# Mixture-of-experts blocks sized by rank: 192, 160 and 128 rows in place of 192 for all

## The diff under test

The experts are ranked by their counts on DVE (`order`: the number of experts with a greater key; the key is 16 x count + 15 - expert, and expert 0, whose weights are loaded before the routing is known, gets a key that puts it at rank 0). Ranks 0 to 4 get a block of 192 places, 5 to 11 one of 160, and 12 to 15 one of 128. What exceeds its block goes to extra blocks of 128 places, of which there is always at least one. With the counts above rank 0 is expert 0 (145), ranks 1 to 4 have 203, 177, 163 and 162, ranks 5 to 11 157 down to 124, and ranks 12 to 15 124 down to 108; the 11 tokens over 192 make one extra block. That is 17 blocks again: 5 of 192, 7 of 160 and 5 of 128.

They run in this order: 192, 128, 192, 128, 192, 128 (one loop of three rounds with two blocks in its body), 192, 192 (a loop of two rounds), seven of 160 (a loop), then the extra block of 128 (a loop), and a last one of 128 behind it. They are called blocks 0 to 16 below. A block of 128 has no second part in down (24 products of 512 columns in place of 40), no copy of `he_h` for it, and no additions on DVE; ACT copies its output and writes it by two DMAs of 64 rows. Blocks of 160 keep all 40 products. Rows that are never written and might be read are zeroed by 11 more DMAs on POOL.

```diff
-CAP = TOK
-ROUNDS = CAP // BN
-EXTRA = 2 * TOK // (BN + 1)
+MID = 160
+XB = P
+XROUNDS = (TOK - XB) // XB
+EXTRA = 16
 MAXB = NE + EXTRA
+YROWS = NE * BN + EXTRA * XB
...
+            def block_weights(before, at):
+                e = sp.value_load(tab[0:1, at], min_val=0, max_val=NE - 1)
+                slices(bass.ds(e, 1), SLOTS * before)
+            with sp.Fori(0, 3) as c:
+                block_weights(2 * c, bass.ds(c + 12, 1))
+                block_weights(2 * c + 1, bass.ds(c + 1, 1))
+            block_weights(6, slice(4, 5))
+            with sp.Fori(0, 7) as c:
+                block_weights(c + 7, bass.ds(c + 5, 1))
+            with sp.Fori(NE - 1, last_block) as i:
+                block_weights(i - 1, bass.ds(i + 1, 1))
+            before_last = sp.value_load(nblk[0:1, 2:3], min_val=NE - 1, max_val=NE + EXTRA - 2)
+            block_weights(before_last, slice(NE - 1, NE))
...
-            gp.dma_start(ys_d[NE * BN:MAXB * BN].rearrange("(p a) (b n) -> p (a b) n", p=64, n=256),
-                         zf[0:64].unsqueeze(1).to_broadcast([64, EXTRA * BN // 64 * 4, 256])).then_inc(S["ys_zero"], 16)
+            gp.dma_start(ys_d[NE * BN:YROWS].rearrange("(p a) (b n) -> p (a b) n", p=64, n=256),
+                         zf[0:64].unsqueeze(1).to_broadcast([64, EXTRA * XB // 64 * 4, 256])).then_inc(S["ys_zero"], 16)
+            main_rows = ys_d[0:NE * BN].rearrange("(b n) (c m) -> n b c m", n=BN, m=256)
+            for ranks, n in ((slice(5, 12), MID), (slice(12, NE), P)):
+                for r in range(ranks.start, ranks.stop):
+                    gp.dma_start(main_rows[n:BN, r], zf[0:BN - n].unsqueeze(1).to_broadcast([BN - n, 4, 256])).then_inc(S["ys_zero"], 16)
...
-            with gp.Fori(1, n_blocks) as i:
+            n_blocks = gp.value_load(nblk[0:1, 0:1], min_val=NE + 1, max_val=NE + EXTRA)
+            last_block = gp.value_load(nblk[0:1, 1:2], min_val=NE, max_val=NE + EXTRA - 1)
+
+            def block_rows(i, at, n):
...
+            with gp.Fori(0, 3) as c:
+                block_rows(2 * c + 1, bass.ds(c + 12, 1), XB)
+                block_rows(2 * c + 2, bass.ds(c + 1, 1), BN)
+            block_rows(7, slice(4, 5), BN)
+            with gp.Fori(0, 7) as c:
+                block_rows(c + 8, bass.ds(c + 5, 1), MID)
+            with gp.Fori(NE - 1, last_block) as i:
+                block_rows(i, bass.ds(i + 1, 1), XB)
+            block_rows(last_block, slice(NE - 1, NE), XB)
...
+                if rest:
+                    for m in range(2):
+                        act.wait_ge(S["down_ps"], 4 * i + m + 1)
+                        a.copy(OUT[:, 512 * m:512 * m + 512], B[4 + m][:, :]).then_inc(S["out_main"], 1)
+                    for m in range(2):
+                        if m == 0:
+                            act.wait_ge(S["down_ps"], 4 * i + 3)
+                        else:
+                            act.wait_ge(S["w_used"], SLOTS * i + SLOTS)
+                        a.copy(OUT_REST[0:rest, 512 * m:512 * m + 512], B[6 + m][REST:REST + rest, :]).then_inc(S["rest_sb"], 1)
+                    act.wait_ge(S["out_main"], 2 * i + 2)
+                    act.dma_start(ys_d[bass.ds(first_row, P)], OUT).then_inc(S["out_d"], 16)
+                    act.wait_ge(S["out_sb"], i + 2)
+                    act.dma_start(ys_d[bass.ds(first_row + P, rest)], OUT_REST[0:rest]).then_inc(S["out_d"], 16)
+                else:
+                    act.wait_ge(S["down_ps"], 4 * i + 1)
+                    a.copy(OUT[:, 0:512], B[4][:, :]).then_inc(S["out_main"], 2)
+                    act.wait_ge(S["w_used"], SLOTS * i + SLOTS)
+                    a.copy(OUT[:, 512:1024], B[5][:, :]).then_inc(S["out_sb"], 1)
+                    act.wait_ge(S["out_main"], 2 * i + 2)
+                    act.wait_ge(S["out_sb"], i + 2)
+                    for m in range(2):
+                        act.dma_start(ys_d[bass.ds(first_row + REST * m, REST)], OUT[REST * m:REST * m + REST]).then_inc(S["out_d"], 16)
+
+                    act.sem_inc(S["he_rest"], KE)
+                    act.sem_inc(S["rest_sb"], 2)
...
+            with act.Fori(0, 3) as c:
+                block_on_act(2 * c, BN * c, BN, XB)
+                block_on_act(2 * c + 1, BN * c + 12 * BN, XB, BN)
+            with act.Fori(0, 2) as c:
+                block_on_act(c + 6, BN * c + 3 * BN, BN, BN)
+            with act.Fori(0, 7) as c:
+                block_on_act(c + 8, BN * c + 5 * BN, MID, MID)
+            with act.Fori(NE - 1, last_block) as i:
+                block_on_act(i, XB * i + NE * BN - (NE - 1) * XB, XB, XB)
+            block_on_act(last_block, (NE - 1) * BN, XB, 0)
...
+            def products(o, w_h, w_l, k, n, first, last):
+                x = x_hl[:, k].rearrange("p r n -> p (r n)") if n == BN else x_hl[:, k, :, 0:n]
+                both = o[:, 0:2 * n] if n == BN else o[:, 0:2 * n].rearrange("p (r n) -> p r n", r=2)
+                T.matmul(both, w_h, x, start=first, stop=False)
+                return T.matmul(o[:, 0:n], w_l, x_hl[:, k, 0, 0:n], start=False, stop=last)
...
-                        if f == KE - 1:
-                            last.then_inc(S["down_ps"], 1)
-                    for n in range(2):
-                        o = B[6 + n][:, :]
-                        w_h, w_l = w_hi[8 + f][:, 512 * n:512 * n + 512], w_lo[8 + f][:, 512 * n:512 * n + 512]
+                        if f == KE - 1 and (rest or m == 0):
+                            last.then_inc(S["down_ps"], 1 if rest else 4)
+                    for m in range(2) if rest else ():
+                        o = B[6 + m][:, :]
+                        w_h, w_l = w_hi[8 + f][:, 512 * m:512 * m + 512], w_lo[8 + f][:, 512 * m:512 * m + 512]
...
+            key, order, room, start = (rt[:, 3, NE * n:NE * n + NE] for n in range(4))
+            low_half = rt[:, 3, 4 * NE:5 * NE]
+            pairs = rt[:, 13:15].rearrange("p a b -> p (a b)")[:, 0:NE * NE].rearrange("p (e f) -> p e f", e=NE)
+            lk(v.scalar_tensor_tensor(out=key, in0=cnt, scalar=float(NE), in1=ebase[:, :], op0=ALU.mult, op1=ALU.add))
+            lk(tt(pairs, key.unsqueeze(1).to_broadcast([P, NE, NE]), key.unsqueeze(2).to_broadcast([P, NE, NE]), ALU.is_gt))
+            lk(v.tensor_reduce(order, pairs, AX.X, ALU.add))
+
+            lk(v.tensor_scalar(room, order, 4.5, -32.0, ALU.is_gt, ALU.mult))
+            lk(v.tensor_scalar(low_half, order, 11.5, -32.0, ALU.is_gt, ALU.mult))
+            lk(v.scalar_tensor_tensor(out=room, in0=room, scalar=float(BN), in1=low_half, op0=ALU.add, op1=ALU.add))
+            lk(v.tensor_scalar(start, order, float(BN), None, ALU.mult))
+            lk(tt(key, cnt, room, ALU.subtract))
...
+            at_rank = rt[0:1, 11:13].rearrange("p a b -> p (a b)")[:, 0:NE * NE].rearrange("p (b e) -> p b e", b=NE)
+            each = lambda x: x.unsqueeze(1).to_broadcast([1, NE, NE])
+            lk(v.tensor_scalar(shift[0:1, 0:2], cum[0:1, NE - 1:NE].to_broadcast([1, 2]), 1.0, None, ALU.max))
+            lk(v.tensor_scalar(total[:, 0:1], shift[0:1, 0:1], float(NE), None, ALU.add))
+            lk(v.tensor_scalar(total[:, 1:2], shift[0:1, 0:1], float(NE - 1), None, ALU.add))
+            lk(v.tensor_scalar(total[:, 2:3], shift[0:1, 0:1], float(NE - 2), None, ALU.add))
+            lk(tt(at_rank, each(order[0:1]), blocks[0:1, 0:NE].unsqueeze(2).to_broadcast([1, NE, NE]), ALU.is_equal))
+            lk(tt(at_rank, at_rank, each(etab[:, :]), ALU.mult))
+            lk(v.tensor_reduce(b64[:, 0:NE], at_rank, AX.X, ALU.add))
```

More of the change, by code:

```diff
@@ L48 @@
 TWO_PI_LO = 2 * math.pi - TWO_PI_HI - TWO_PI_MID
-assert CAP % BN == 0 and L * SQ == P and 2 * REST == P
+assert max((2 * TOK - k * (BN + 1)) // XB + k for k in range(2, 5)) == EXTRA and L * SQ == P and 2 * REST == P
 def hybrid_step(nc, x_prompt, x_sample, c_prompt, c_sample, state_re, state_im, w_ada, b_ada, g_mix, g_ffn,
@@ L1200, in block_on_pe @@
                             at = 2 * P * k + P * o
-                            last = products(B[2 * m + o], w_hi[n][:, at:at + P], w_lo[n][:, at:at + P], 4 * kh + k,
+                            last = products(B[2 * m + o], w_hi[s][:, at:at + P], w_lo[s][:, at:at + P], 4 * kh + k, n,
                                             kh == 0 and k == 0, kh == 1 and k == KD // 2 - 1)
@@ L1640, in _ @@
             v.tensor_copy(lists[:, :, :], list_f).then_inc(S["list_sb"], 1)
-            lk(v.scalar_tensor_tensor(out=pos, in0=blk, scalar=float(BN), in1=pos, op0=ALU.mult, op1=ALU.add))
             lk(v.tensor_copy(lst[:, :, :].rearrange("p k t -> p (k t)"), pos))
```

210 lines of the change are left out of this document (105 added, 105 removed).

## The program it belongs to

```python
for e in range(N_EXPERTS):                       # 16 experts, D_EXPERT = 512
    he = jax.nn.silu(h @ w_gate[e]) * (h @ w_up[e])
    y = y + gate[:, e:e + 1] * (he @ w_down[e]).astype(F32)
```

## Baseline

| | |
|---|---|
| Median of 3 runs (lowest to highest) | 1046.88 us (1046.54 to 1048.63) |
| The profiled execution's own time | 1046.79 us |
| Its span in the trace | 1045.1 us |
| PE, DVE, ACT busy | 93%, 71%, 49% of the span |
| Products of gate and up | L1188 and L1189, 1088 of each: 17 blocks of 64 pairs |
| Start of the first block on PE | 497.70 us |
| Start of the last block on PE | 959.65 us |
| Bytes moved by DMA | 221.10 MB, mean 212 GB/s |

### One profiled run, no edit

One profiled execution on the slowest core, in us unless ns is written; L12 is line 12 of the kernel. 1 busy time (PEld: TensorE's weight loads), 2 busy tenths in 40 slices (PEclk: granted clock), 3 DMA queues, 4 the chain that ended last, 5 costly groups with the idle time before them and its releaser, 6 DMA issues.

```text
span 1045.1 us, 16501 instructions
## 1 busy us (share of the span) xinstructions
PE 968.2 (93%) x5644; PEld 797.3 (76%) x5644; DVE 745.8 (71%) x1339; ACT 516.3 (49%) x846; POOL 136.8 (13%) x175
## 2 busy tenths in 40 slices
PE   4799999999999999962999999999999999999775
PEld 3355787566678788852999999999999999999732
DVE  4499134987735555567778888888888888889448
ACT  6431234211136333251576777667666767776323
POOL 7000003222401000000101111110011010110061
PEclk9899999999999999975899999999999999999978
DMA  9901495453567961181688888888898888887086
GB/s 303 386 37 46 130 104 107 151 175 125 198 219 288 205 166 53 45 302 31 194 279 276 275 259 263 269 268 278 280 287 280 275 278 278 258 274 245 31 283 259
DMA packets 134476, 221.10 MB, mean 212 GB/s; under 512 B 12028, under 2 KB 90568, under 8 KB 134424
## 3 DMA queue, kind: packets, MB, share of 16 engines
q1 hardware_dynamic: 116344, 161.46, 50.2%
q0 software_dynamic: 10080, 32.66, 11.0%
q10 hardware_dynamic: 8016, 26.49, 6.7%
HBM read 182.76 MB, written 36.61 MB: 210 GB/s over the span
## 4 chain that ended last, share of the span: by engine, by line
PE 85%; DVE 4%; DMA 4%; SPq 3%; ACT 2%; issue 1%; POOL 0%; ACTq 0%; DVEq 0%; POOLq 0%
PE bank L1188 21%; PE bank L1189 9%; PE bank L935 6%; PE bank L969 6%; PE bank L1128 3%; PE bank L1130 3%; PE bank L1129 3%; PE bank L1214 3%; PE bank L1216 3%; PE bank L1215 3%; PE bank L1222 3%; PE bank L1223 3%; DVE arena L1255 3%; PE bank L1068 2%; PE bank L1178 2%; DMA arena<-in_w_ada_dram 2%
## 5 line engine op out<-in xcount | busy, mean ns | idle before, releaser
L1188 PE MATMUL bank<-x_hl,w_hi 128*128 128x384 f32 x1088 | 313.1, 361 | 2.1 <-DVE x_hl L1255 2.1
L1255 DVE TENSOR_TENSOR w_lo<-w_raw,w_hi 128x1024 fp32r<-128x1024 f32 x204 | 243.3, 1220 | 66.7 <-ACT w_hi L761 66.6
L1189 PE MATMUL bank<-x_hl,w_lo 128*128 128x192 f32 x1088 | 273.5, 251 | 0.0
L1189 PEld LDWEIGHTS bank<-x_hl,w_lo 128*128 128x128 f32 x1088 | 209.3, 192 | 0.6
L1188 PEld LDWEIGHTS bank<-x_hl,w_hi 128*128 128x128 f32 x1088 | 205.7, 189 | 3.0 <-issue 2.4
L761 ACT CAST w_hi<-w_raw 128x1024 fp32r<-128x1024 f32 x204 | 203.7, 1052 | 2.5 <-DVE arena L1255 1.8
L1255 DVE TENSOR_TENSOR arena<-arena 128x512 f32<-128x512 f32 (+10 forms) x265 | 129.2, 490 | 25.2 <-ACT arena L727 16.6
L1255 DVE TENSOR_TENSOR arena<-bank,arena 128x512 f32<-128x512 f32 (+1 forms) x70 | 45.6, 681 | 58.7 <-PE bank L1130 33.9
L1672 DVE TENSOR_REDUCE arena<-bank 128x192 f32<-128x384 f32 x136 | 69.1, 550 | 9.8 <-PE bank L1189 9.7
L935 PE MATMUL bank<-arena 128*128 128x384 f32 x192 | 64.7, 501 | 3.2 <-ACT arena L606 3.2
L969 PE MATMUL bank<-arena 128*128 128x384 f32 x192 | 64.4, 490 | 1.1 <-ACT arena L659 1.1
(11 more groups left out here) (309 smaller groups left out, 1531.5 us busy)
## 6 DMA issues: line engine op xcount, KB each, us to landing
w_raw<-in_w_gate_dram SPq DMA_DIRECT2D x68, 512.0 KB, 5.9
w_raw<-in_w_up_dram SPq DMA_DIRECT2D x68, 512.0 KB, 4.7
w_raw<-in_w_down_dram SPq DMA_DIRECT2D x68, 512.0 KB, 4.3
...
expert_rows<-arena POOLq DMA_DIRECT2D x1, 8448.0 KB, 50.0
...
```

The lines of the kernel that those rows point to most:

```text
L1188: T.matmul(o[:, 0:2 * BN], w_h, x_hl[:, k].rearrange("p r n -> p (r n)"), start=first, stop=False)
L1189: return T.matmul(o[:, 0:BN], w_l, x_hl[:, k, 0], start=False, stop=last)
L1255: return v.tensor_tensor(o, a, b, op)
```

## Timing with the edit

The kernel now needs 3.4% less time.

The changed kernel takes 1011.38 us (median of 4 runs, 1009.76 to 1013.42) against 1046.71 (4 runs, 1044.61 to 1048.63) for the kernel before, timed beside it: ratio 0.9664, 95% interval 0.9638 to 0.969. It is 35 us faster. The forecast was 1005 with a range of 996 to 1019, so the direction and the size of the gain came out and the point was 6.4 us too low.

The account below looks back on a forecast made before the run. PE was taken as the bound (28.7 us a block), DVE with ACT close behind (28.6). Blocks -46.0, routing +3.8, last output -0.4 and restarts +1.0 sum to -41.6 us: 1005 us, range 996 to 1019.

Parts of the forecast that it names:

- The floor: In PE's product pairs, the narrow product is held at 0.110 us by the next weight load; pairs 0.257 and 0.231 us.
- The table loads: On ACT, two loads of 1.28 us leave most blocks; DVE with ACT falls from 27.4 to 25.6 us in blocks of 160.
- the turn of rows: On PE, the turn's second half has 64 rows in place of 96, saving 0.2 us per block of 160.
- The wait of 1.1 us: In blocks of 128, PE waits 1.1 us for DVE's last `he_l`, which ends 18.7 us into the block.
- The 1.0 us kept for restarts: Added for PE's restarts after its four waits and for entering new loops: 1.0 us (0 to 6).
- the rest behind the last block: At the end, the last output no longer waits for DVE's addition: -0.4 us (0 to -0.8).
- A: On PE, no load floor: pairs shrink with their columns; 995 us in all; chance 8%.
- B: DVE with ACT stays the limit, missing table loads bring nothing; blocks of 160 take 27.4 us, total 1017; chance 12%.
- C: DMA limited to 275 GB/s: blocks 1 to 15 save 14.6 us and not 39, total 1028; chance 7%.
- D: Long loop bodies are loaded again when jumped back over; 1009 to 1023 us in all; chance 5%.
- E: Waits in blocks of 128 halve PE's clock through the block behind; falls in all four give 1109 us; chance 4%.
- F: Routing gives more than one extra block or a rank in the wrong place; each block 22 us more; chance 2%.

Follow-up runs that it names:

- low64: Changed kernel with the low-weight product of each pair streaming 64 of 160 columns in the blocks of 160; 1012.94 us, ratio 0.966 to the kernel before.
- high256: Changed kernel with the high-weight product streaming 256 of 320 columns in 7 of 8 pairs in blocks of 160; 1002.34 us, ratio 0.9561 to the kernel before.
- tables_back: Changed kernel with an Exp ahead of ACT's three later loops, so each round loads two tables again; 1022.13 us, ratio 0.9764 to the kernel before.
- turn_full: Changed kernel with PE turning 96 rows in every half, also for smaller blocks; 1010.97 us, ratio 0.9653 to the kernel before.
- best_two: Changed kernel with 96 rows in every turn and a silu ahead of ACT's first loop; 1011.17 us, ratio 0.966 to the kernel before.
- after_again: The changed kernel run again unedited; 1011.84 us, ratio 0.9668 to the kernel before.

## Afterwards

### Why the prediction was right, and where it was off

**The start and the last blocks.** The first block started 3.8 us later as predicted, partly by luck. From the counts to `lists` DVE took 3.1 us more (3.0 predicted), to `nblk` 4.5 (4.45), and the gap behind it shrank by 0.64 (0.6); but 0.57 us of slack behind it went, where 0.1 had been taken, so that the routing cost 3.3 us, and the chain happened to begin 0.45 us late. The cost of a pair was 0.259 us at 160 (320 and 160 columns; 720.55 to 737.15 are 64) and 0.2305 at 128, against 0.257 and 0.231. The floor was read right, as `low64` and `high256` show. Block 16 took 20.28 us (20.3). Block 15 took 22.45 (22.4), but by two errors that cancel: PE's wait was 0.42 us and not 1.1, and the turn took 1.41 us and not about 0.85.

**The table loads.** That they leave, and that PE then keeps the lead, was right: `tables_back` puts the round of DVE and ACT at 27.38 (27.4 predicted) and `high256` lets it go down to 25.6 (25.6). What was missed is that against the loop with loads this was worth only 0.1 us in a steady block.

**The step that failed: the turn of rows.** "A third of half of 1.27 us = 0.2" less for the shorter half was a proportion with no row behind it. It costs 0.13 more, and `turn_full` gives that back. That is 0.33 us in each of seven blocks; 64 pairs gave 1.58 and not 1.75 (0.17), and the products of down behind the turn took 0.03 more: 27.28 and not 26.75, 3.75 us in all. The same term stood in blocks 0, 2 and 4 with 0.4 each; these took 0.1 to 0.4 more than before, part of it by the turn and part by the table loads at their heads (`best_two`: 28.72). 1.95 us in all.

**The second: why PE waits in blocks of 128.** The wait of 1.1 us had been reckoned from DVE alone, whose last `he_l` was to end 18.7 us into the block. Where no later cast is late it ends at 18.0 and the wait is 0.4. The rest is weights that land late, a term that the forecast had at nothing. That blocks 3 and 5 came near 1.1 (0.88 and 0.89; 0.40 and 1.31) is luck of the sum and not the mechanism of the prediction. In block 1 the weights are later still, 1.5 to 2.6 us of wait, and behind such a wait the clock can fall. That made 3.3 us in the profiled execution and 0.6 in `after_again`; with blocks 3 and 5, 3.6.

These make 3.75 + 1.95 + 3.6 = 9.3. The 1.0 us kept for restarts was not needed on top, and the rest behind the last block was shorter by 1.0 and not 0.4. That leaves 7.7 of the 7.9 us by which the forecast is off for the traced pair, whose spans are 33.7 us apart where 41.6 were forecast.

**The rivals.** A is out by `low64`. B is out in blocks of 160, but its number was right for a kernel that keeps the loads. C, with 275 GB/s as a wall, is out: blocks 3, 5 and 15 ran at 321 to 329 GB/s (block 1 at 295). Its mechanism is there in a small way, late slices in blocks of 128. D: 28 loads of code in all show no reload at the jumps. E: the fall of the clock that it feared exists, but block 2 behind it ran at 1.00. Its mechanism stood at 4% and was priced by whole blocks; the real price is 1.6 us (`low64` block 1, 25.70 with a wait of 2.22, against 23.39 with 1.51). F: 17 blocks.
